# Hybrid SSD trunk on 8 cores: the diagonal part of y as matmuls of 32 tokens on four column strips

## What was changed

Each head's matmul becomes four. The stationary operand is a slice of 32 columns of m (32 tokens), placed on one of the four 32-column strips of the array; the moving operand is the same 64 columns of xdt each time, and the result goes to the 32 PSUM partitions of that strip.

```diff
+STRIP = 32
...
                     for h in range(HG):
                         cols = slice(h * HD, (h + 1) * HD)
-                        last = pe.matmul(bank[BANK[stage]][:, cols], m[g % 2][:, c, h], xdt[:, c, cols],
-                                         start=True, stop=True)
+                        for at in range(0, P, STRIP):
+                            rows = slice(at, at + STRIP)
+                            last = pe.matmul(bank[BANK[stage]][rows, cols], m[g % 2][:, c, h, rows], xdt[:, c, cols],
+                                             start=True, stop=True, tile_position=(0, at))
                     last.then_inc(y_diag_psum.sem, 1)
```

## The computation

```python
xdt = x * dtc[..., None]
seg = a_cs[:, :, :, None] - a_cs[:, :, None, :]
decay_ls = jnp.exp(jnp.where(mask, seg, -jnp.inf))            # mask: lower triangle
cb = jnp.einsum("bclgn,bcsgn->bclsg", cc, bc)
m = cb[..., None] * decay_ls
y_diag = jnp.einsum("bclsge,bcsgep->bclgep", m, xdt)          # the part that the change touches
...
y_off = jnp.einsum("bclgn,bcgepn->bclgep", cc, prev) * jnp.exp(a_cs)[..., None]
return (y_diag + y_off).reshape(bsz, seqlen, D_INNER)
```

## Baseline

| | before |
|---|---|
| median of 2 runs | 883.35 us |
| the profiled execution's own time | 882.88 us |
| its span on the slowest core (all cores: 877.5 to 881.1) | 881.1 us |
| TensorE matmul (PE) busy | 855.0 us (97%), 4732 records |
| TensorE weight load (PEld) busy | 734.5 us (83%), 4732 records |
| VectorE (DVE) busy | 628.7 us (71%) |
| ScalarE (ACT) busy | 509.2 us (58%) |
| GpSimd (POOL) busy | 277.9 us (32%) |
| granted TensorE clock, mean of the core | 0.995 |

### Profiler output for the unedited kernel

How to read it: one execution, slowest core, us unless ns; L and a number is a source line. 1 busy time by engine, 2 the same in 40 slices (tenths; PEclk the granted TensorE clock), 3 DMA queues, 4 the chain that set the end, 5 groups by cost and what they waited for, 6 DMA issues and landing times.

```text
span 881.1 us, 12928 instructions; the slowest of 8 cores (877.5 to 881.1 us)
## 1 busy us (share of the span) xinstructions
PE 855.0 (97%) x4732; PEld 734.5 (83%) x4732; DVE 628.7 (71%) x1128; ACT 509.2 (58%) x754; POOL 277.9 (32%) x334
## 2 busy tenths in 40 slices
PE   5999999999999999999999999999999998999996
PEld 4878888888888888888887988888898988999884
DVE  4869997556986755976769759648874827756565
ACT  6486656575656676655645664555365444445564
POOL 2647870000220000320135437715852780000001
PEclk9999999999999999999999999999999999999999
DMA  8785546666444685443464743582464344575661
GB/s 234 250 267 146 189 138 223 228 229 212 153 149 148 206 276 180 170 151 121 148 200 120 217 167 111 163 284 89 142 217 156 105 141 145 161 272 186 187 178 73
DMA packets 50895, 157.14 MB, mean 178 GB/s; under 512 B 4848, under 2 KB 13456, under 8 KB 50832
## 3 DMA queue, kind: packets, MB, share of 16 engines
q1 hardware_dynamic: 48480, 148.94, 52.3%
q10 hardware_dynamic: 2352, 7.37, 2.5%
HBM read 144.72 MB, written 11.57 MB: 177 GB/s over the span
## 4 chain that ended last, share of the span: by engine, by line
PE 85%; DVE 7%; ACT 3%; issue 2%; DMA 2%; POOL 1%; SPq 0%; ACTq 0%; DVEq 0%
PE bank L1417 25%; PE bank L1419 25%; PE bank L1418 24%; PE bank L1571 3%; PE bank L1632 1%; DMA w_again<-in_units 1%; DVE conv_out L1176 1%; PE bank L1605 1%; DVE m L1246 1%; PE bank L1524 1%; PE bank L1525 1%; DMA xin<-in_x 1%; POOL w_lo L747 1%; ACT w_hi L793 1%; PE bank L1623 1%
## 5 line engine op out<-in xcount | busy, mean ns | idle before, releaser
L1417 PE MATMUL bank<-h_hi,w_hi 128*128 128x512 f32 (+2 forms) x920 | 335.9, 365 | 4.4 <-DVE pf L1312 2.9
L1419 PE MATMUL bank<-h_hi,w_lo 128*128 128x512 f32 (+2 forms) x920 | 329.3, 358 | 0.0
L1418 PE MATMUL bank<-h_lo,w_hi 128*128 128x512 f32 (+2 forms) x920 | 328.5, 357 | 0.0
L747 POOL TENSOR_TENSOR w_lo<-w_raw,w_hi 128x256 fp32r<-128x256 f32 x272 | 230.2, 879 | 209.2 <-ACT w_hi L793 209.1
L1417 PEld LDWEIGHTS bank<-h_hi,w_hi 128*128 128x128 f32 x920 | 174.1, 189 | 28.4 <-DVE pf L1312 3.4
L1419 PEld LDWEIGHTS bank<-h_hi,w_lo 128*128 128x128 f32 x920 | 174.0, 189 | 25.7
L1418 PEld LDWEIGHTS bank<-h_lo,w_hi 128*128 128x128 f32 x920 | 174.4, 190 | 22.7
L1176 DVE SCALAR_TENSOR_TENSOR conv_out<-cbuf,par,conv_out 128x512 f32<-128x512 f32 x160 | 128.7, 804 | 60.9 <-ACT conv_out L882 55.2
L793 ACT ACTIVATE w_hi<-w_raw 128x1024 fp32r<-128x1024 f32 x114 | 119.7, 1056 | 67.1 <-DMA w_raw<-in_units 66.3
L756 POOL TENSOR_TENSOR h_lo<-xch,h_hi 128x256 fp32r<-128x256 f32 x48 | 42.4, 904 | 240.6 <-ACT h_hi L828 240.6
L888 ACT ACTIVATE conv_out<-conv_out,par 128x512 f32<-128x512 f32 x80 | 57.7, 721 | 83.9 <-DVE conv_out L1180 83.7
(11 more groups left out here) (235 smaller groups left out, 1283.4 us busy)
## 6 DMA issues: line engine op xcount, KB each, us to landing
w_raw<-in_units SPq DMA_DIRECT2D x114, 512.0 KB, 4.0
w_again<-in_units SPq DMA_DIRECT2D x60, 512.0 KB, 4.8
w_lo<-lo_scratch SPq DMA_DIRECT2D x60, 512.0 KB, 5.7
lo_scratch<-w_lo SPq DMA_DIRECT2D x20, 512.0 KB, 5.9
xch<-in_x_channels SPq DMA_DIRECT2D x12, 512.0 KB, 8.1
xrows<-in_x ACTq DMA_DIRECT2D x12, 512.0 KB, 8.1
m<-acs_scratch SPq DMA_DIRECT2D x8, 512.0 KB, 9.0
xin<-in_x SPq DMA_DIRECT2D x4, 512.0 KB, 7.6
```

What stands on the lines that cost most here:

```text
L747: last = pool.tensor_tensor(w_lo[s][:, part], w_raw[s][:, part], w_hi[s][:, part].bitcast(F32), ALU.subtract)
L1417: pe.matmul(dst, lh, rh, start=start, stop=False)
L1418: pe.matmul(dst, lh, rl, start=False, stop=False)
L1419: return pe.matmul(dst, ll, rh, start=False, stop=stop)
```

## Expected

The prediction took TensorE to bound the kernel: 14.2 us more in y_diag plus 1 us for entering and leaving strips, 883.35 + 15.2 = 898.5 us. The range was 883 to 925 us.

## Timing with the edit

Run time stayed within half a per cent, down by 0.44%.

The changed kernel takes 879.55 us (median of 9 runs) beside 883.39 us for the kernel before (8 runs on the same chip). The ratio is 0.9956, with a 95% interval from 0.9945 to 0.9967: faster by 3.8 us, between 2.9 and 4.9 us.

What follows compares the result with a forecast made beforehand.

Steps and rivals of the forecast that it cites:

- TensorE bounds the kernel here, so what the stretches do goes to the end almost one for one: Four y_diag stretches, 14.0 us in all: PE is 85% of the chain, so changes there reach the end; nothing else moves.
- The 128-column load sets the pace of before, not the 64 moving columns: y_diag before: overlapped weight loads of 192 ns each were said to limit the pace of 109 ns a record.
- A narrow record takes 55 ns, for its 64 moving columns go by all the same: y_diag after: estimated 50 ns or a little more for 64 moving columns, taken as 55 ns for each of 512 records.
- the 98 ns of six records with 128 moving columns: Pace read from the profile before; the prediction based its estimate for 64 moving columns, 50 ns or a little more, on it.
- Records on different strips run one after another, taken as the likeliest case: y_diag after: 512 records at 55 ns take 28.2 us, 14.2 us more than before; within 2% overall had chance 0.58.
- If the strips do run side by side, the pace can fall to 27 ns and the time stays at 883 us: y_diag after, alternative case: 27 ns a record, about 883 us; faster by over 2% had chance 0.02.
- the low end of the range: Whole kernel: 883 us, the lowest time in the predicted range, from strips running side by side.
- 1 us for entering and leaving the strips eight times: Around the four y_diag stretches: an estimated 1 us added for switching into and out of strips.
- both readings of "strip": y_diag after: records on different strips run one after another, 898.5 us, or side by side, about 883 us.

## Afterwards

### Why the prediction was wrong

The kernel became 3.8 us faster (ratio 0.9956, 0.9945 to 0.9967), because matmuls on the four column strips of the array run side by side: in each of the four stretches of y_diag, one for each group of heads, 128 narrow float32 records start 15 ns apart, 1.93 us in all, where 32 wide ones took 3.49 us. With the same records put in an order that keeps eight heads on one strip, the stretch took 5.91 us and the kernel was slower than before the change by 1.04% (0.8% to 1.29%). The overlap between strips is the main cause; narrow records alone would have been a loss.

- **TensorE bounds the kernel here, so what the stretches do goes to the end almost one for one.** Right in three of four stretches, as far as the traces show: from the start of the stretch of group 2 to that of group 3 every core took 77.2 us before and 75.8 us after. In group 0 TensorE waits, 7.8 us behind y_diag, for ScalarE to empty a PSUM bank, and ScalarE's chain (exponentials of m that wait for VectorE, a table load, zs, zps) does not move. The wait grew from 0.3 to 1.8 us on every core. With the strips in that group alone the kernel took 1.0016 (1.0003 to 1.003) of the time before, so nothing of that 1.45 us arrives, and a little is lost. Behind the longer wait the granted clock fell from 2.4 to 1.2 GHz for a short stretch on 10 of 24 profiled cores (three of the changed kernel, seven in two profiles with the strips in group 0 alone), and on none of 16 where the wait was 0.3 us; with the strips in group 0 alone it cost such a core 0.9 us. That the wait is what lowers the clock is argued from this count, not shown. Three stretches of 1.45 us are 4.35 us, inside the interval of 2.9 to 4.9 us; the lower clock can account for the 0.5 us between that and the measured 3.8 us, but no run sets it apart.
- **The 128-column load sets the pace of before, not the 64 moving columns.** Borne out, by exclusion: with 32 moving columns the wide stretch stayed at 3.49 us at full clock, and narrow records on one strip came every 56 ns instead of 112. Load and matmul were narrowed together, so that it is the load of the two is argued. The Trainium skill, "TensorE: Matmul & The Clock Gate", section "LDWEIGHTS (loading the stationary operand)", gives the load as columns / 1.2 ns, an estimated 107 ns for 128; the pace of the wide records here, 112 ns, agrees with it, while a load's own record lasts 192 ns.
- **A narrow record takes 55 ns, for its 64 moving columns go by all the same.** Right for one strip: 56 ns. It was got in part by luck. It halved the 98 ns of six records with 128 moving columns, but that mean counts the 31 ns from the last of them to the next unit as a full step; the six start 111 to 112 ns apart, and half of that is the 56 ns. So those rows did not show a pace that is the same at 64 and 128 columns because of the load alone: at 128 columns the moving side comes to an estimated 112 ns (twice the 56), as much as the wide load.
- **Records on different strips run one after another, taken as the likeliest case.** This is the step that failed. Records on different strips overlap: they start 15 ns apart, against 56 ns on one strip. The step made 28.2 us of the 512 records of the four stretches, where they take 4 x 1.93 = 7.7 us. It sent the forecast to 898.5 us, on the wrong side of 883.4.
- **If the strips do run side by side, the pace can fall to 27 ns and the time stays at 883 us.** The case was seen, and mis-sized. 27 ns was a quarter of the wide load, so the loads of the four strips were still thought to queue. A set of four starts every 56 ns, 14 ns a record, so four loads do not take four times 27 ns. Their records too start within about 20 ns, which says that they overlap; that a narrow load simply costs no more than 14 ns would fit as well. This also put the low end of the range at the time of before and left out what happened, 3.5 us below it. One sentence of the Trainium skill, "TensorEngine Tiling (Array Packing)", section Key Properties, says that different tiles can execute LdWeights and Matmul in parallel, and these traces agree: four records start within about 20 ns.
- **1 us for entering and leaving the strips eight times.** It is about 0.1 us a stretch, 0.4 us in all. Section Key Properties of the same page of the Trainium skill has a change of tiling mode drain the engine; of such a drain the trace shows no more than 0.32 instead of 0.23 us from start to start.

The prediction named both readings of "strip", one after another and side by side, but priced the second so that it could not decide the sign. Nothing in the trace of before had a strip in it, so the rows could not choose between them. The sum for the second was to be made from what a strip then costs (four records in the 55 ns that it had for one), which would have given 32 x 0.055 = 1.8 us a stretch.

### What to carry to other kernels

A matmul whose weight load lasts longer than its moving columns can gain from narrower column strips: here a wide float32 load of 128 columns at 112 ns gave way to four loads and four matmuls in 56 ns. It needs neighbours in the order on different strips; eight on one strip in a row turned a gain of 0.44% into a loss of 1.04%. And look one unit further before counting it: the stretch whose next wait is for an engine that does not move gives nothing, and here, where the wait grew to 1.8 us, 10 of 24 cores also lost granted clock behind it.

### What was not expected of the hardware

- Changing between the whole array and strips cost about 0.1 us a stretch.
- Order alone, with the same instructions and data, is worth 5.91 - 1.93 = 4.0 us in a stretch of 128 records.
- With 32 moving columns instead of 64, sets of four narrow float32 records start every 33 ns instead of 56 where the pace is steady. The Trainium skill, "TensorEngine Tiling (Array Packing)", section Instruction Overhead, has a matmul of one moving column last as long as one of 60. For the float32 records here the step from 64 to 32 columns still takes 23 ns off a set and 0.64 us off a stretch, so for them the measurement decides; whether float32 takes longer for each column was not tested.
- With 32 moving columns on the whole array, the granted clock fell to half before the end of eight of 32 stretches; with 64 it did so in none, and the kernel with half of y_diag left out took 886.82 us in its profiled execution.
